# Moving the stages behind VectorE one to three slots later in a slot-ordered gated DeltaNet kernel

## The chip, the cores and the metric

The kernel runs on all 8 cores of one Trainium2 chip. Every core runs the same program on its own data: two new streams of 4096 frames and four running streams of 32 frames. Nothing is exchanged between cores. The metric is the device time of one execution in microseconds, that of the slowest core. On each core five engines work from queues of their own, in order: TensorE (PE), VectorE (DVE), ScalarE (ACT), GpSimd (POOL) and SyncE (SP), which here only issues DMAs. They wait for each other by semaphores.

## What is computed

One layer with a sandwich norm. The hidden width is 1024, the projection has 4104 columns.

```python
h    = RMSNorm_pre(x)
proj = h @ w_in      # [B_a | C_a | X_a | Z_a | q k v | Z_g | a_dec | b_beta]
y_a  = B_a * conv3_causal(C_a * X_a) * silu(Z_a)
q,k,v = silu(conv4_causal(qkv_pre)); q, k L2-normalised      # 4 heads x 128
g = -exp(A_log) * softplus(a_dec + dt_bias); beta = sigmoid(b_beta)
S_t = exp(g_t) (I - beta_t k_t k_t^T) S_{t-1} + beta_t k_t v_t^T
o_t = q_t^T S_t / sqrt(dk)
y_g = RMSNorm_head(o) * silu(Z_g)
y   = x + RMSNorm_post(concat(y_a, y_g) @ w_out)
```

The outputs are y, the last rows that the two convolutions need next time, and the last state S. The recurrence is evaluated in tiles of 128 frames: within a tile a unit lower triangular matrix is inverted, and the state S goes from tile to tile.

## The kernel before, in words

**Tiles and blocks.** A core works through 33 blocks. Block 0 is the four short streams (one tile of 128 rows), every other block is 256 frames of a stream (two tiles), so there are 65 tiles. The projection is done by block, the recurrence and the output projection by tile.

**The order of the work** is written out once, by `stage_order` (line 68). It gives each stage a slot and a rank, and sorts all of them by slot, then rank. Every engine walks the same sorted list and issues its own part of each stage. So a stage's place in the list fixes its place in the queue of every engine that it uses, its waits included. A tile has 19 slots (`SLOTS`), a block 38. Projection stages have fixed places: sixteen pairs of half chunks (`mm`, eight matmuls of 256 columns each, line 538), the evictions of their banks (`qev`, `gev`, `zev`, `cev` on ACT, `xev`, `bev` on DVE), and for each of the six q/k/v pairs of chunks the history copy `hin` and the first tap `tap` of the convolution on POOL (line 1079), the other three taps `conv` on DVE in two halves of three instructions each (line 894), and `silu` on ACT (line 766). The two banks pP are a ring: a job starts when the job two before it has been evicted.

**The stages of a tile's recurrence**, with the engine that runs each:

- `kv`, `kk`, `kq` (PE): transposes of k and v, k·kᵀ and k·qᵀ. `kk` (line 592) needs the last level of the tile before, as they share the bank pG[2].
- `ksq` (ACT), `nrm` (DVE, then POOL): sum of squares of k (`ssk`, line 931), `kdec` (936), `nb` and `nbp` (940, 944). POOL's part makes `nk` and `sk` (1127, 1131).
- `q0` (DVE, 950 and 953), `q0t` (PE, 607), `p0` (ACT, 793), `attn` (DVE, 957 and 962).
- Seven levels of doubling. `lv` is on PE: products for pm (620) and qm (624), and the sum (630), which from level 2 on needs the sum before. `lve` is the eviction: ACT copies pm (797) and qm (800), DVE adds the sum (967).
- The state step: `s1` (PE) reads the state for k (649) and for q (653), `re` is r on DVE (974) and ov on ACT (806), `s2` (PE, 660) needs r, `z` (ACT, 812), `s3` (PE, 674 and 678), `os` (DVE, 991 and 996), `sbf` (POOL, 1141) casts the state for the next tile.
- The output: `osq` (ACT), `osr` (DVE, 1007), `ff` (POOL, the power at 1150 and the product at 1154), `fin` (PE, 695), `mix` (DVE, 1017), `out` (PE, 707, twice), `ysq` (ACT, 823), `yrs` (POOL, 1157 to 1164), `yn` (DVE, 1024), `yadd` (POOL, 1168), `yst` (the store, SP).

Stages of three tiles are under way at once. With slots counted from the start of a block's first q pair (slot 0), the levels of one tile, the output of the tile before and the convolutions interleave. Two more names used below: `gts` (POOL, 1122), a masked copy that `q0` needs, and `qsq` (POOL, 1118), the squares of q. `gg` (DVE, 871 and 874) makes the log gates, `tiny` (PE, 561 to 563) their sums, `egx` (ACT, 744) their exponentials, once in a block. `hb` (DVE, 856), `xt` (PE, 529) and `hT` (ACT, 728) prepare the next block's normalised input. `xconv` (DVE, 916) and `xtap` (POOL, 1092) are the short convolution of group A. `dec` (PE, 569 and 571) and `dexp` (ACT) make the decay matrices.

Of the kernel before, what the change touches and what calls it, by code (L numbers as in the profile page):

```python
# [147 lines left out]
def build_program(n_pseq=2, seq_len=4096, n_sseq=4, s_len=32):  # L148
# [82 lines left out]
    with es:  # L231
# [284 lines left out]
        def _(e):  # L516
            w = Once(e)
            w.wait_ge(s["ident"], 4)
            for st, i, x in order:
# [32 lines left out]
                elif st == "tiny":  # L552
# [80 lines left out]
                elif st == "s1":  # L633
                    qk = qkvT[block_of(t) % 2]
                    w.wait_ge(s["mix"], t)
                    w.wait_ge(s["yn"], 2 * t)
                    if t == 0:
                        w.wait_ge(s["sbs"], 1)
                        for c, out, sem in ((4, pG[3], "s1k"), (0, pO[0], "s1q")):
                            for h in HS:  # L640
                                for q in range(4):
                                    r0 = 32 * q
                                    ins = e.matmul(heads(out)[r0:r0 + 32, h, :], lhsT=qk[:, c + h, r0:r0 + 32],
                                                   rhs=Sbf_s[:, 4 * q + h, :], start=True, stop=True)
                            ins.then_inc(s[sem], 1)
                    else:
                        w.wait_ge(s["sbf"], t)
                        for h in HS:
                            ins = e.matmul(heads(pG[3])[:, h, :], lhsT=qk[:, 4 + h, cols(t)], rhs=Sbf[:, h, :],
                                           start=True, stop=True)  # L650
                        ins.then_inc(s["s1k"], 1)
                        for h in HS:
                            ins = e.matmul(heads(pO[0])[:, h, :], lhsT=qk[:, h, cols(t)], rhs=Sbf[:, h, :],
                                           start=True, stop=True)
                        ins.then_inc(s["s1q"], 1)
# [563 lines left out]
```

## Time and profile before

| | us |
|---|---|
| median of 3 runs | 2559.94 (2551.41 to 2562.81) |
| the profiled execution | 2549.61 |
| its span, slowest core (5) | 2548.0 |
| spans of all cores | 2521.3 to 2548.0 |
| PE, DVE, ACT, POOL busy on core 5 | 1933.3, 1793.1, 1295.6, 1163.5 |
| mean granted TensorE clock, core 5 | 0.903 of 2.4 GHz |

The profile shows one execution. Times are microseconds from the first instruction of the core. A row of a timeline gives start and duration of a group of like instructions, its engine and line, what it writes and reads, the count, and in brackets how long the engine had been idle before it and what ended the wait. A row's duration reaches to the end of the last instruction's pipeline, so the next row starts some 0.1 to 0.2 us before it ends.

### The profile page before, as it was taken

How to read it: one execution, taken by the hardware profiler on the slowest of the kernel's cores; microseconds unless marked ns; L12 is line 12 of the kernel's file. 1: busy time of each engine (PE TensorE's matmuls, PEld its weight loads, DVE VectorE, ACT ScalarE, POOL GpSimd, SP SyncE). 2: the span in 40 equal slices, each digit the busy share in tenths (PEclk: the TensorE clock that was granted, in tenths of full speed). 3: DMA queues.
4: the chain of work that ended last, by engine and by line, in shares of the span. 5: the costliest groups of instructions: out<-in, count | busy, mean ns of one | idle time of the engine just before them, and what ended most of it. 6: DMA issues, size and time to landing. Idle time of an engine off the chain costs nothing.

```text
span 2548.0 us, 60095 instructions; the slowest of 8 cores (2521.3 to 2548.0 us)
## 1 busy us (share of the span) xinstructions
PE 1933.3 (76%) x18689; PEld 1550.1 (61%) x18689; DVE 1793.1 (70%) x3923; ACT 1295.6 (51%) x2743; POOL 1163.5 (46%) x1876
## 2 busy tenths in 40 slices
PE   0240788888888888888877888888888888888864
PEld 0130566676666666666665667666666666666743
DVE  0320777777777777777766777788777777777764
ACT  0110455665555555555554555555566555555533
POOL 0010455454555555455543545455555455554533
PEclk9865889999999999999997989999999999999886
DMA  5798311111111111111134111111111111111071
GB/s 71 198 83 1 92 59 51 51 39 47 51 39 47 51 48 37 51 51 51 51 35 34 55 51 35 51 51 51 51 51 48 38 51 46 39 51 51 18 33 47
DMA packets 106774, 131.16 MB, mean 51 GB/s; under 512 B 70880, under 2 KB 76128, under 8 KB 106464
## 3 DMA queue, kind: packets, MB, share of 16 engines
q1 hardware_dynamic: 106464, 127.33, 23.8%
q8 instruction: 158, 2.59, 0.4%
q14 instruction: 152, 1.25, 0.2%
HBM read 91.52 MB, written 35.79 MB: 50 GB/s over the span
## 4 chain that ended last, share of the span: by engine, by line
PE 43%; DVE 20%; issue 16%; SPq 6%; POOL 4%; ACT 4%; DMA 3%; another core or an unknown queue 1%; DVEq 1%; ACTq 0%; POOLq 0%
PE ps_pP L538 18%; PE ps_pO L707 9%; DVE sb_accq L894 6%; SPq L478 3%; DMA sb_xres<-w_in 3%; PE ps_pG L620 3%; PE ps_pG L630 2%; PE ps_pP L569 2%; PE ps_pG L624 2%; DVE sb_yt L1024 2%; DVE sb_qm L950 2%; DVE sb_rv L974 1%; POOL sb_GTs L1122 1%; DVE sb_S L991 1%
## 5 line engine op out<-in xcount | busy, mean ns | idle before, releaser
L538 PE MATMUL ps_pP<-sb_hT,sb_w_in_bf 128*128 128x256 bf16 (+1 forms) x8448 | 1115.2, 284 | 129.2 <-DVE sb_w_in_bf L850 74.1
L538 PEld LDWEIGHTS ps_pP<-sb_hT,sb_w_in_bf 128*128 128x128 bf16 x8448 | 827.2, 103 | 264.6 <-issue 139.5
L894 DVE SCALAR_TENSOR_TENSOR sb_accq<-sb_pre,sb_cqw_t,sb_accq 128x256 f32<-128x256 f32 (+1 forms) x1188 | 593.6, 555 | 107.2 <-POOL sb_accq L1079 106.7
L967 DVE TENSOR_TENSOR sb_tm<-ps_pG,sb_tm 128x512 bf16<-128x512 f32 x390 | 268.0, 687 | 236.7 <-PE ps_pG L630 224.7
L797 ACT CAST sb_pm<-ps_pG 128x512 bf16<-128x512 f32 x390 | 227.9, 584 | 152.1 <-PE ps_pG L620 151.9
L1079 POOL TENSOR_SCALAR sb_accq<-sb_pre,sb_cqw_t 128x256 f32<-128x256 f32 (+1 forms) x396 | 197.1, 510 | 229.3 <-ACT sb_pre L759 226.7
L766 ACT ACTIVATE sb_qkvT<-sb_accq 128x512 bf16<-128x512 f32 (+1 forms) x198 | 123.7, 625 | 298.1 <-DVE sb_accq L894 298.0
L800 ACT CAST sb_qm<-ps_pG 128x512 bf16<-128x512 f32 x325 | 194.8, 599 | 0.0
L759 ACT COPY sb_pre<-ps_pP 128x512 f32<-128x512 f32 (+1 forms) x198 | 114.4, 578 | 152.6 <-PE ps_pP L538 148.9
L620 PE MATMUL ps_pG<-sb_pm,sb_qm 128*128 128x128 bf16 x1560 | 154.3, 222 | 35.3 <-ACT sb_qm L800 20.6
L630 PE MATMUL ps_pG<-sb_tm,sb_pm 128*128 128x128 bf16 x1560 | 152.0, 220 | 31.2 <-DVE sb_tm L967 31.2
L1168 POOL TENSOR_TENSOR sb_xres<-sb_yt,sb_xres 128x1024 f32<-128x1024 f32 x65 | 160.0, 2461 | 6.9 <-DVE sb_yt L1024 6.9
L620 PEld LDWEIGHTS ps_pG<-sb_pm,sb_qm 128*128 128x128 bf16 x1560 | 114.6, 100 | 76.9 <-issue 64.6
L916 DVE SCALAR_TENSOR_TENSOR sb_acc<-sb_ua,sb_caw_t,sb_acc 128x256 f32<-128x256 f32 (+1 forms) x264 | 111.7, 485 | 64.8 <-POOL sb_acc L1092 64.5
L1157 POOL TENSOR_TENSOR sb_ss2s<-sb_ss 128x1 f32<-128x1 f32 x65 | 13.2, 202 | 303.5 <-ACT sb_sqf L823 303.5
L812 ACT ACTIVATE sb_zv<-ps_pG,sb_nbp 128x128 bf16<-128x128 f32 x260 | 74.9, 385 | 142.2 <-PE ps_pG L660 133.6
L823 ACT ACTIVATE sb_sqf<-ps_pO 128x512 f32<-128x512 f32 x130 | 78.7, 605 | 131.9 <-PE ps_pO L707 127.0
L707 PE MATMUL ps_pO<-sb_w_out_bf,sb_mixA 128*128 128x512 bf16 x520 | 136.3, 385 | 1.3 <-DVE sb_mixG L1017 1.2
L707 PE MATMUL ps_pO<-sb_w_out_bf,sb_mixG 128*128 128x512 bf16 x520 | 135.0, 382 | 0.0
L630 PEld LDWEIGHTS ps_pG<-sb_tm,sb_pm 128*128 128x128 bf16 x1560 | 105.0, 98 | 39.8 <-issue 35.8
L624 PE MATMUL ps_pG<-sb_qm,sb_pm 128*128 128x128 bf16 x1300 | 128.7, 223 | 0.0
L1150 POOL TENSOR_TENSOR sb_ff<-sb_fb,sb_pw 128x4 f32<-128x4 f32 x65 | 78.3, 1205 | 109.3 <-DVE sb_fb L1011 109.3
(144 smaller groups left out, 3506.7 us busy)
## 6 DMA issues: line engine op xcount, KB each, us to landing
sb_xt<-xp SPq DMA_DIRECT2D x32, 1024.0 KB, 5.0
sb_xres<-xp SPq DMA_DIRECT2D x64, 512.0 KB, 4.2
yp<-sb_xres SPq DMA_DIRECT2D x64, 512.0 KB, 2.9
sb_xres<-w_in SPq DMA_DIRECT2D x22, 512.0 KB, 7.6
sb_yt<-w_in SPq DMA_DIRECT2D x10, 512.0 KB, 7.6
sb_xres<-w_out SPq DMA_DIRECT2D x5, 512.0 KB, 18.2
sb_yt<-w_out SPq DMA_DIRECT2D x3, 512.0 KB, 6.9
sb_xres<-sg SPq DMA_DIRECT2D x4, 256.0 KB, 3.9
```

The source lines that it names most:

```text
L538: ins = e.matmul(bank(kind, b, k)[:, hf * nt(b):(hf + 1) * nt(b)], lhsT=w_in_bf[:, kk, c * 128:(c + 1) * 128], rhs=hT[b % 2][:, kk, 0:nt(b ...
L620: ins = e.matmul(heads(pG[0])[:, h, :], lhsT=qp[:, h, :], rhs=pp[:, h, :], start=True, stop=True)
L624: ins = e.matmul(heads(pG[1])[:, h, :], lhsT=pp[:, h, :], rhs=qp[:, h, :], start=True, stop=True)
L630: ins = e.matmul(heads(pG[2])[:, h, :], lhsT=pp[:, h, :], rhs=tsum(t, x - 1)[:, h, :], start=True, stop=True)
L707: ins = e.matmul(pO[x][:], lhsT=lhsT, rhs=w_out_bf[:, k, x * 512:(x + 1) * 512], start=k == 0, stop=k == 7)
L766: e.activation(out=qkvT[b % 2][:, c0:c0 + 2, 0:nt(b)], in_=accq[n % 3][:, 0:2 * nt(b)].rearrange("p (c l) -> p c l", c=2), func=AF.Silu).t ...
L797: e.copy(out=pm[x % 2][:], in_=heads(pG[0])).then_inc(s["lpe"], 1)
L800: e.copy(out=qm[x % 2][:], in_=heads(pG[1])).then_inc(s["lqe"], 1)
L894: e.scalar_tensor_tensor(out=av[:, c], in0=pv[:, c, :, j:j + ln], scalar=cqw_t[:, c0 + c, j:j + 1], in1=av[:, c], op0=ALU.mult, op1=ALU.ad ...
L967: e.tensor_tensor(out=tsum(t, x)[:], in0=heads(pG[2]), in1=tsum(t, x - 1)[:], op=ALU.add).then_inc(s["lte"], 1)
L1079: e.tensor_scalar(out=av[:, c], in0=pv[:, c, :, 0:ln], scalar1=cqw_t[:, c0 + c, 0:1], scalar2=0.0, op0=ALU.mult, op1=ALU.add).then_inc(s[" ...
L1168: e.tensor_tensor(out=xres[:, t % 2, :], in0=yt[:], in1=xres[:, t % 2, :], op=ALU.add).then_inc(s["yadd"], 1)
```

## The change

In `stage_order` the stages of a tile's recurrence move. `a` is the slot where the tile's preparation starts and `c` is `a` + 19:

- `kk` from a+1 to a+2, `q0` and `kq` from a+3 to a+4, `attn` and `q0t` from a+4 to a+5, `p0` from a+5 to a+6, each level and its eviction one slot later.
- `s1` is cut into `s1k` (c+1) and `s1q` (c+3), `re` into `r` (c+2, DVE) and `ov` (c+4, ACT). `s2` moves from c+3 to c+4, `z` from c+4 to c+5, `s3` from c+5 to c+7, `os` from c+6 to c+8, `sbf` from c+7 to c+9.
- `osq`, `osr`, `ff`, `fin`, `mix`, `out`, `ysq`, `yrs`, `yn`, `yadd` and `yst` are two slots later; `yn` also goes from rank 4 to rank 0.
- `tiny` makes the gate sums of both tiles of a block with three matmuls instead of six. The helper `gate` reads the new layout.

The projection, the convolutions, `hb`, `xt`, `hT`, `qsq`, `gts`, `nrm`, `kv` and `ksq` keep their slots. No instruction of the recurrence is added.

```diff
-        add(72 + 1, 1, "s3x", 0)
-        add(72 + 2, 1, "osx", 0)
-        add(72 + 4, 8, "so", 0)
+        add(75, 1, "s3x", 0)
+        add(76, 1, "osx", 0)
+        add(78, 8, "so", 0)
...
-        for slot, rank, stage in ((-2, 7, "qsq"), (-1, 7, "gts"), (0, 2, "kv"), (1, 2, "kk"), (1, 2, "ksq"), (1, 2, "fa"),
-                                  (2, 2, "nrm"), (3, 2, "q0"), (3, 2, "kq"), (4, 2, "attn"), (4, 2, "q0t"), (5, 2, "p0")):
+        for slot, rank, stage in ((-2, 7, "qsq"), (-1, 7, "gts"), (0, 2, "kv"), (2, 2, "kk"), (1, 2, "ksq"), (1, 2, "fa"),
+                                  (2, 2, "nrm"), (4, 2, "q0"), (4, 2, "kq"), (5, 2, "attn"), (5, 2, "q0t"), (6, 2, "p0")):
             add(a + slot, rank, stage, t)
         for v in range(1, NLEV + 1):
-            add(a + 4 + 2 * v, 2, "lv", t, v)
-            add(a + 5 + 2 * v, 2, "lve", t, v)
+            add(a + 5 + 2 * v, 2, "lv", t, v)
+            add(a + 6 + 2 * v, 2, "lve", t, v)
         c = a + SLOTS
-        for slot, rank, stage in ((1, 1, "s1"), (2, 1, "re"), (3, 1, "s2"), (4, 1, "z"), (5, 1, "s3"),
-                                  (6, 1, "os"), (7, 1, "sbf"), (7, 3, "osq"), (8, 3, "osr"), (9, 3, "ff"), (11, 3, "fin"),
-                                  (12, 3, "mix"), (16, 3, "yrs"), (17, 4, "yn")):
+        for slot, rank, stage in ((1, 1, "s1k"), (2, 1, "r"), (3, 1, "s1q"), (4, 1, "s2"), (4, 1, "ov"), (5, 1, "z"),
+                                  (7, 1, "s3"), (8, 1, "os"), (9, 1, "sbf"), (9, 3, "osq"), (10, 3, "osr"), (11, 3, "ff"),
+                                  (13, 3, "fin"), (14, 3, "mix"), (18, 3, "yrs"), (19, 0, "yn")):
             add(c + slot, rank, stage, t)
         add(c + (4 if t else 20), 8, "xres", t)
-        add(c + (18 if t else 24), 7, "yadd", t)
-        add(c + (19 if t else 25), 8, "yst", t)
+        add(c + (20 if t else 26), 7, "yadd", t)
+        add(c + (21 if t else 27), 8, "yst", t)
         for x in range(2):
-            add(c + 13 + x, 5, "out", t, x)
-            add(c + 14 + x, 3, "ysq", t, x)
+            add(c + 15 + x, 5, "out", t, x)
+            add(c + 16 + x, 3, "ysq", t, x)
...
-                    out, n = bank(st, b, x), 16 if b == 0 else 4
-                    for j in range(ntile(b)):
-                        g, o = gt[b % 2][:, j, :], 12 * j
-                        e.matmul(out[:, o:o + 4], lhsT=mi, rhs=g, start=True, stop=True)
-                        e.matmul(out[:, o + 4:o + 8], lhsT=sl, rhs=g, start=True, stop=True)
-                        ins = e.matmul(out[:, o + 8:o + 8 + n], lhsT=cs(C_ONE), rhs=gseg[:] if b == 0 else g,
-                                       start=True, stop=True)
-                    ins.then_inc(s["ring"], 1)
+                    out, n = bank(st, b, x), 4 * ntile(b)
+                    g = gt[b % 2][:, 0:ntile(b), :].rearrange("p j h -> p (j h)")
+                    e.matmul(out[:, 0:n], lhsT=mi, rhs=g, start=True, stop=True)
+                    e.matmul(out[:, n:2 * n], lhsT=sl, rhs=g, start=True, stop=True)
+                    e.matmul(out[:, 2 * n:24], lhsT=cs(C_ONE), rhs=gseg[:] if b == 0 else g, start=True,
+                             stop=True).then_inc(s["ring"], 1)
...
-                elif st == "s1":
+                elif st in ("s1k", "s1q"):
                     qk = qkvT[block_of(t) % 2]
-                    w.wait_ge(s["mix"], t)
-                    w.wait_ge(s["yn"], 2 * t)
...
+                    c, out = (4, pG[3]) if st == "s1k" else (0, pO[0])
+                    if st == "s1k":
+                        w.wait_ge(s["mix"], t)
+                        if t == 0:
+                            w.wait_ge(s["sbs"], 1)
+                        else:
+                            w.wait_ge(s["sbf"], t)
                     else:
-                        w.wait_ge(s["sbf"], t)
...
+                        w.wait_ge(s["yn"], 2 * t)
+                    for h in HS:
...
+                            ins = e.matmul(heads(out)[:, h, :], lhsT=qk[:, c + h, cols(t)], rhs=Sbf[:, h, :],
                                            start=True, stop=True)
...
+                    ins.then_inc(s[st], 1)
...
-                elif st == "re":
+                elif st == "ov":
...
-                elif st == "re":
+                elif st == "r":
```

The order that results around the places where the prediction argues, in slots of a block (t is the block's first tile in the levels, t-1 the tile before):

| slot | DVE before | DVE after | POOL after |
|---|---|---|---|
| 7 | lve6[t-1], yn | | tap 1, qsq[t] |
| 8 | conv 1a | lve6[t-1], conv 1a | yrs, hin 2, gts[t] |
| 9 | lve7[t-1], conv 1b | yn, conv 1b | |
| 10 | fa[t] | lve7[t-1], fa[t] | yadd |
| 11 | r[t-1], nrm[t] | r[t-1], nrm[t] | nrm[t], tap 2 |
| 12 | q0[t], conv 2a | conv 2a | xrs, hin 3 |
| 13 | attn[t], conv 2b | q0[t], conv 2b | |
| 14 | hb 0 | attn[t], hb 0 | |
| 15, 16 | os[t-1], conv 3a | conv 3a | tap 3 |
| 17 | osr, hb 1, conv 3b | os[t-1], hb 1, conv 3b | hin 4 |
| 18, 19 | lve2[t] | lve2[t], osr[t-1] | sbf |
| 20 | lve3 | | ff, tap 4 |
| 21 | mix, conv 4a | lve3, conv 4a | |
| 22 | lve4, conv 4b | conv 4b | |
| 23 | abe | lve4, abe, mix | tap 5 |

## Rows read from the trace of the kernel before

**Rows 1.** Page, part 2: granted TensorE clock in 40 slices, tenths of full speed.

```profile
PEclk9865889999999999999997989999999999999886
```

**Rows 2.** Line 744, once a block, between 370 and 1210 us.

```profile
L744 ACT ACTIVATE sb_eg<-ps_pP x13: 190/190/191, 374.4 to 1201.4; 128x24 f32<-128x24 f32 x13
```

**Rows 3.** Waits of PE, 400 to 2400 us: total, times, longest.

```profile
PE ps_pG L660 <- DVE sb_rv L974: 109.1, 56, 3.6
PE ps_pG L592 <- DVE sb_tm L967: 51.6, 29, 2.7
```

**Rows 4.** Timeline of PE over one block: start, duration, group, idle before.

```profile
1012.60 1.91 PE L538 MATMUL ps_pP<-sb_hT,sb_w_in_bf 128*128 128x256 bf16 x16
...
1014.57 0.39 PE L630 MATMUL ps_pG<-sb_tm,sb_pm 128*128 128x128 bf16 x4
...
1034.88 3.44 PE L538 MATMUL ps_pP<-sb_hT,sb_w_in_bf 128*128 128x256 bf16 x16 [1.05 <-ACT sb_sza L780]
...
1038.74 0.39 PE L630 MATMUL ps_pG<-sb_tm,sb_pm 128*128 128x128 bf16 x4
...
1048.54 0.39 PE L630 MATMUL ps_pG<-sb_tm,sb_pm 128*128 128x128 bf16 x4
...
1058.89 0.55 PE L660 MATMUL ps_pG<-sb_rv,sb_tm 128*128 128x128 bf16 x4 [3.28 <-DVE sb_rv L974]
...
1060.46 0.54 PE L561 MATMUL ps_pP<-sb_gt,sb_cst 128*128 128x4 f32 x2
...
1062.99 0.59 PE L607 MATMUL ps_pG<-sb_ident,sb_qm 128*128 128x128 bf16 x4
...
1072.54 0.39 PE L630 MATMUL ps_pG<-sb_tm,sb_pm 128*128 128x128 bf16 x4
```

**Rows 5.** Timeline of DVE over the same block.

```profile
1015.74 1.40 DVE L1024 SCALAR_TENSOR_TENSOR sb_yt<-ps_pO,sb_rstd,sb_lnpost_bc 128x512 f32<-128x512 f32 x2
1017.06 3.60 DVE L894 SCALAR_TENSOR_TENSOR sb_accq<-sb_pre,sb_cqw_t,sb_accq 128x256 f32<-128x256 f32 x3
...
1023.88 0.67 DVE L931 TENSOR_REDUCE sb_ssk<-sb_sqf 128x4 f32<-128x512 f32 x1
...
1025.39 0.18 DVE L944 RECIPROCAL sb_nbp<-sb_nb 128x4 f32<-128x4 f32 x1 [0.17 <-ACT sb_zv L812]
...
1027.32 1.26 DVE L894 SCALAR_TENSOR_TENSOR sb_accq<-sb_pre,sb_cqw_t,sb_accq 128x256 f32<-128x256 f32 x3
...
1034.67 0.67 DVE L1007 TENSOR_REDUCE sb_sso<-sb_sqf 128x4 f32<-128x512 f32 x1
...
1036.37 1.27 DVE L894 SCALAR_TENSOR_TENSOR sb_accq<-sb_pre,sb_cqw_t,sb_accq 128x256 f32<-128x256 f32 x3
1037.56 0.68 DVE L967 TENSOR_TENSOR sb_tm<-ps_pG,sb_tm 128x512 bf16<-128x512 f32 x1
...
1056.03 1.67 DVE L916 SCALAR_TENSOR_TENSOR sb_acc<-sb_ua,sb_caw_t,sb_acc 128x256 f32<-128x256 f32 x4 [2.15 <-POOL sb_acc L1092]
```

**Rows 6.** Timeline of POOL over the same block.

```profile
1017.77 2.60 POOL L1168 TENSOR_TENSOR sb_xres<-sb_yt,sb_xres 128x1024 f32<-128x1024 f32 x1
1020.34 1.44 POOL L1122 TENSOR_TENSOR sb_GTs<-sb_GTi,sb_cst 128x512 f32<-128x512 f32 x1
...
1026.20 0.93 POOL L1079 TENSOR_SCALAR sb_accq<-sb_pre,sb_cqw_t 128x256 f32<-128x256 f32 x2
...
1035.97 1.35 POOL L1150 TENSOR_TENSOR sb_ff<-sb_fb,sb_pw 128x4 f32<-128x4 f32 x1 [1.96 <-DVE sb_fb L1011]
1037.58 1.04 POOL L1154 TENSOR_TENSOR sb_rr<-sb_ov,sb_ff 128x512 bf16<-128x512 f32 x1 [0.27 <-POOL sb_ff L1150]
```

**Rows 7.** Timeline of ACT over the same block.

```profile
1037.73 0.63 ACT L766 ACTIVATE sb_qkvT<-sb_accq 128x512 bf16<-128x512 f32 x1 [1.12 <-DVE sb_accq L894]
1038.95 0.59 ACT L797 CAST sb_pm<-ps_pG 128x512 bf16<-128x512 f32 x1
...
1039.90 1.05 ACT L728 COPY sb_hT<-ps_pP 128x1024 bf16<-128x1024 bf16 x1
```

More of the change, by code:

```diff
@@ L337, in over_cols, with gate @@
             return c.unsqueeze(2).to_broadcast([128, 4, 128])
-        def gate(t):
-            o = 12 * ((t + 1) % 2) if t else 0
-            return eg[block_of(t) % 3], o
+        def gate(t, kind, n=4):
+            b = block_of(t)
+            o = 4 * (kind * ntile(b) + tj(t))
+            return eg[b % 3][:, o:o + n]
         def egb(t):
-            g, o = gate(t)
-            return g[:, o:o + 4]
+            return gate(t, 0)
         def ekd(t):
-            g, o = gate(t)
-            return g[:, o + 4:o + 8]
+            return gate(t, 1)
         def egl(t, n):
-            g, o = gate(t)
-            return g[:, o + 8 + n:o + 9 + n]
+            return gate(t, 2, 16 if t == 0 else 4)[:, n:n + 1]
         def tj(t):
@@ L632, in _ @@
                         ins.then_inc(s["lvt"], 1)
-                elif st == "s1":
+                elif st in ("s1k", "s1q"):
                     qk = qkvT[block_of(t) % 2]
-                    w.wait_ge(s["mix"], t)
-                    w.wait_ge(s["yn"], 2 * t)
[L637 to L645, printed above, removed]
-                    else:
-                        w.wait_ge(s["sbf"], t)
-                        for h in HS:
-                            ins = e.matmul(heads(pG[3])[:, h, :], lhsT=qk[:, 4 + h, cols(t)], rhs=Sbf[:, h, :],
-                                           start=True, stop=True)
[L651 to L655, printed above, removed]
@@ new lines, in _ @@
+                    c, out = (4, pG[3]) if st == "s1k" else (0, pO[0])
[5 more added lines that the diff above has]
+                            w.wait_ge(s["sbf"], t)
+                    else:
+                        w.wait_ge(s["yn"], 2 * t)
+                    for h in HS:
+                        if t == 0:
+                            for q in range(4):
+                                r0 = 32 * q
+                                ins = e.matmul(heads(out)[r0:r0 + 32, h, :], lhsT=qk[:, c + h, r0:r0 + 32],
+                                               rhs=Sbf_s[:, 4 * q + h, :], start=True, stop=True)
+                        else:
+                            ins = e.matmul(heads(out)[:, h, :], lhsT=qk[:, c + h, cols(t)], rhs=Sbf[:, h, :],
+                                           start=True, stop=True)
```

## The prediction

> **What bounds the kernel now.** I read the granted clock first, then the period, then PE's waits, then the timelines of one block, engine by engine. The clock in the 40 slices stays at 9 tenths after the start, so the body is no story of a cold TensorE [rows 1]. The once-a-block line runs from 374.4 to 1201.4 us in 12 intervals: 68.9 us a block, and 30 such blocks make most of the span [rows 2]. PE waits for r in 56 of 57 tiles, 1.95 us each, and `kk` waits for the last level sum once a block, 1.8 us [rows 3]. So PE is held up by DVE, but only at the joint between two tiles. That is where the timelines matter.
>
> I cut a block at the starts of the level-3 and level-6 sums (line 630) [rows 4]:
> - joint into the block's second tile, J1: level 6 at 1014.57 to level 3 at 1038.74, 24.2 us;
> - levels 3 to 6 of that tile, L1: to 1048.54, 9.8 us;
> - joint into the next block's first tile, J2: to 1072.54, 24.0 us;
> - levels 3 to 6 there, L2: the rest of the 68.9 us, 10.9 us.
>
> In L1 and L2 PE runs without a gap and sets the time. In the joints DVE works nearly back to back: its queue from 1015.74 to the level-2 sum at 1037.56 has idle spots of 0.2 us [rows 5]. In J2 it also idles 2.15 us, since POOL's `xtap` stands behind `yadd` and `gts`, and PE then sits 3.28 us before s2 [rows 4, 5]. **A joint is as long as DVE's queue between level 6 and level 2**, so what decides is not how far a consumer has been moved on PE but which DVE instructions now stand ahead of it, and what those wait for.
>
> **Unit costs.** PE: 16 projection matmuls and one level group (4608 columns) take 1014.57 - 1012.60 = 1.97 us, 0.43 ns a column: a half chunk 0.87, a level group 0.22, a half of `out` 1.73. At the lower level of the clock a half chunk takes 1.7 (3.44 for two) [rows 4]. DVE: conv half 1.2, yn 1.32 (start to start), a level sum or another 512-column pass 0.6, four 128-column passes 1.05. From ssk's start to the end of nbp it is 1.7 [rows 5]. POOL: yadd 2.4 to 2.6, gts 1.3, the pair of taps 0.93 [rows 6].
>
> **POOL holds DVE up.** The conv half at 1017.06 took 3.60 us instead of 1.26, and its end at 1020.6 is the end of yadd (1017.77 + 2.60 = 1020.37) plus one last instruction [rows 5, 6]. So a conv instruction that meets a large two-operand pass on POOL stands until that pass is over. The Trainium skill (SBUF — State Buffer, "Who interferes with whom") has it that a DVE instruction with two SBUF inputs contends with a GpSimd instruction that reads SBUF, the loser blocking for the whole instruction. The trace agrees for yadd, but by the rule the short powers would lock too, and beside ff's power (1035.97, 1.35 us) the conv half at 1036.37 took its plain 1.27 [rows 5, 6]. By the rule the power for the next block's norm would add up to 0.7 us a block to the sum below, by the row nothing; I take nothing.
>
> **J1 after the change**, in us from the start of the level-6 sum. Level-6 sum on DVE 0.56 to 1.16 (PE's group of 0.39 and the hand-over, about 0.6 in all, stand between PE's start and DVE's). Next now stands conv 1a (before: yn). rstd2 is ready at about 1.4: before, yn could start at 1015.74 - 1014.57 = 1.2, and out, ysq and POOL's tap 1 and qsq stand in nearly the same distance now. Then gts starts at 1.5, ahead of yadd, and lasts to 2.8: it stops the second conv instruction, and conv 1a ends at 3.6 instead of 2.4. yn to 4.95; yadd runs 5.0 to 7.4 and meets conv 1b, which ends at 8.3 (its price: 0 to 2.6; I take 2.2, from the 3.60 row). Level-7 sum 8.9, fa, r 10.0 (before 9.3, as the next start is 1023.88), ssk and kdec 11.2, nbp 11.6. PE reaches `kk` at 4.8 and stands 4 us until the level-7 sum; this costs nothing by itself, DVE is the later one. **New stall one:** conv 2a now stands ahead of q0 and needs tap 2, which on POOL stands behind `nrm`. Ssk's start to tap 2's end is 1027.13 - 1023.88 = 3.25 us, to nbp's end 1.7 [rows 5, 6]: DVE idles 1.4 us (before, q0 and t0 filled it). conv 2a 14.2, q0 and t0 15.8, conv 2b 17.0, vs and attn 18.2, hb 18.9, conv 3a 20.1, the state and ov 21.7, hb 22.4, conv 3b 23.6, level-2 sum 24.2. Before it was 1037.56 + 0.68 - 1014.57 = 23.7, with osr in it (about 1.0, start of the reduce at 1034.67), which now follows. **New stall two:** on ACT silu 3 (slot 18) now stands ahead of level 2's copies (slot 19) and waits for conv 3b: 23.7 + 0.54 + 0.95 to 1.1 = 25.3 [rows 7]. Level 3's sum starts at 25.8, against 24.2: **+1.6**.
>
> **L1 after.** Level 4 starts at 2.25 instead of about 2.0: level 3's copies stand behind qev 4 and hT (1.0). **New stall three:** osr, now after the level-2 sum, lets the power start only at -0.7 (taken back from the level-3 sum). Power and product last to 1.7 (1037.58 + 1.04 - 1035.97 = 2.65, less 0.25 for the shorter power), tap 4 to 2.6, conv 4a and 4b to 5.0, and the level-4 sum, now behind both, to 5.6. PE, with nothing but 2.2 us of work after level 4 at 2.9, stands until level 5's sum at 5.8 and then until mix (abe 0.24, mix 0.7) at 6.7. Then out 1.73, half chunk 0.87, out 1.73, half chunk 0.87, level group: level 6's sum at 12.2, against 9.8: **+2.4**, of which 0.87 is a half chunk that was in J1 before.
>
> **J2 after.** Level-6 sum to 1.2, xev to 2.1, yn waits for rstd2 (ysq, then silu 5, qsq, yrs on POOL) until 2.8, level-7 sum 4.75, gg 5.2. POOL: gts to 4.1, xtap 5.0, then yadd to 7.4, which holds xconv: 9.0 (before 1056.03 + 1.67 - 1048.54 = 9.2). r 10.05, s2 10.2, against 1058.89 - 1048.54 = 10.35. So the 2.15 us of idle are exchanged for xev and yn ahead of the level-7 sum and for the lock. PE still stands over 3 us there and falls to the lower clock. `tiny` took 1062.99 - 1060.46 = 2.5 us at that level between kq and q0t; now it is half as many matmuls and lies in the stall, a gain of up to 2.5. But bev (0.65) comes ahead of q0, and s3 behind dec 0 (1.1 us). Kdec 11.3, q0t 14.4, x chunk 16.5, dec 17.9, s3 18.3, level 1 18.8, dec 19.9, chunk, level 2, chunk, chunk, level 3's sum 23.6, against 24.0: **-0.4**. As J2 with its phase of the clock varies (24.0 to 24.7), I allow -1.1.
>
> **L2 after:** the order within it is the same, and bev and osr are done in time: 10.7 to 10.9, **0**.
>
> **Sum.** 25.8 + 12.2 + 23.6 + 10.8 = 72.4 us a block, against 68.9 to 69.0: +3.4. Times 30 blocks: +102 us. The last tile ends two slots later with nothing beside it, some 3 us. From the profiled execution's 2549.6 (its span of 2548.0 and 1.6 around it) that is 2655; the median of the runs shown stands 10 above the profiled one, so 2660 us by the median. The other stages (the state step, the stores, s3x, osx) have over 3 us between tiles and cost nothing; if the state step's extra slots were felt, they'd be felt in J2, at 0.6 us a block at most. SP's loads for xres are issued 15 slots before yadd.
>
> Bounds. The lock's price on conv 1a and 1b, 0 to 3.8 of 3.4 taken: if nothing met, J1 is 1.6 to 3 shorter. Stall three, 0 to 2.4. On the other side, PE's longer stands in J1 (4 us before kk, 2.4 before level 3) may bring the lower clock into L1: 3.4 us of it cost 1.7 at half speed [rows 4]. So a block changes by +1.5 to +5.5: 2605 to 2730 is the likeliest case's own range.
>
> **Rivals.**
> - *The distance pays* (other side). PE's waits for r and for the level sum, 160.7 us over 29 blocks, 5.5 a block [rows 3], go because each consumer stands a slot further off, and with the 3.28 us stand the lower clock goes too. For it: half of these waits end while DVE works on something else that is needed later. Against it: the stand moves to the next DVE result. It decides if stalls one to three cost under 1 us together. A third to a whole of 5.5 us gone, times 30: 2560 - 55 to 2560 - 165, some 2460. Chance 0.2.
> - *It evens out*: J1 and L1 lose 1 to 2 us, J2 wins as much by tiny and the missing low clock: within 13 us of 2560. Chance 0.08.
> - *The clock makes it worse*: two more stretches of low clock a block on PE-bound work, +3.4 on the forecast's 3.4: 2660 + 100 = 2760. Speaks for it: the stand of 4 us. Against: the one of 1.8 us before kk [rows 3] leaves the slices at 9 tenths [rows 1]. Chance 0.1.
> - *Forecast*: chance 0.62.
>
> The range 2540 to 2735 leaves out most of the first rival and of the third. A kernel of this spread can't tell less than 0.5% (13 us) from no change. Faster 0.2, same 0.08, slower 0.72.
>
> **What would show it.** In the profile after: the once-a-block line at intervals of 72 us; in J1, PE before `kk` idle for 3 to 4 us (before 1.7), DVE idle 1.4 us before conv 2a with POOL's tap as releaser, a conv half of 3 us right after yn; silu 3 on ACT directly ahead of level 2's copies, and level 3 late; in L1, PE waiting for the level-4 sum or for mix, for 1.5 us and more; in J2, s2 waiting about as long as before. Wrong it would be if kk's and r's waits shrink and no new one stands before levels 3 and 5.

## The result and the profile after

The changed kernel takes 2710.4 us (median of four runs, 2701.3 to 2728.2) against 2559.9 us for the kernel before on the same chip: a ratio of 1.060, interval 1.054 to 1.066. It is 150 us slower. The forecast was 2660 us: the sign and the place were right, the size was a third short. In some executions the cores of one die show a lower granted clock and take some per cent longer; the ratios leave them out.

The page of the changed kernel, slowest core: its span, the engines' busy times, the granted clock in 40 slices.

```profile
span 2699.8 us, 59711 instructions; the slowest of 8 cores (2666.2 to 2699.8 us)
...
PE 1956.8 (72%) x18497; PEld 1529.6 (57%) x18497; DVE 1836.8 (68%) x3923; ACT 1317.1 (49%) x2743; POOL 1152.9 (43%) x1876
...
PEclk9755998889999899998888888998999898899886
```

17 of the 40 slices now read 8, where 6 did before [rows 1]. The page gives no reason yet, so I cut the body as the prediction does, at the starts of the level-3 and level-6 sums, now line 626. Means over the blocks outside the sequence boundary, us, slowest core of each profiled run. The last column is the time in a block with the granted clock at its lower level, 1.2 GHz.

| | L2 | J1 | L1 | J2 | block | at 1.2 GHz |
|---|---|---|---|---|---|---|
| before | 10.70 | 23.99 | 9.81 | 24.44 | 68.94 | 8.6 |
| forecast | 10.8 | 25.8 | 12.2 | 23.6 | 72.4 | |
| after | 10.77 | 26.26 | 13.67 | 23.46 | 74.16 | 12.6 |

5.2 us a block times 30 blocks is 157 us, against 152 between the two profiled executions (2701.3 and 2549.6). So the four stretches account for all of it.

PE's waits of the changed kernel, 400 to 2500 us (total, times, longest); the first and third line answer to [rows 3].

```profile
PE ps_pG L588 <- DVE sb_tm L961: 123.9, 56, 3.9
PE ps_pG L616 <- ACT sb_qm L794: 65.0, 29, 2.3
PE ps_pG L654 <- DVE sb_rv L968: 49.0, 27, 1.8
PE ps_pG L603 <- DVE sb_qm L944: 47.2, 28, 3.1
...
PE ps_pO L701 <- DVE sb_mixG L1011: 14.1, 28, 0.6
```

The wait for r fell from 109.1 us to 49.0, and `kk`'s rose from 51.6 us to 123.9. Two were small before, 11.9 us in 29 times and 10.9 us in 27 over 400 to 2400 us: level 3's products wait for ACT's copy, and `q0t` for q0 (`sb_qm`), now 65.0 and 47.2 us. The same two in the kernel before:

```profile
PE ps_pG L620 <- ACT sb_qm L800: 11.9, 29, 0.4
PE ps_pG L607 <- DVE sb_qm L950: 10.9, 27, 0.7
```

How much of these is price the timelines must say. PE in one J1 and L1 (start, duration, group, idle before):

```profile
993.78 0.39 PE L626 MATMUL ps_pG<-sb_tm,sb_pm 128*128 128x128 bf16 x4
...
1002.58 0.38 PE L588 MATMUL ps_pG<-sb_qkvT 128*128 128x128 bf16 x4 [3.92 <-DVE sb_tm L961]
...
1009.30 0.38 PE L603 MATMUL ps_pG<-sb_ident,sb_qm 128*128 128x128 bf16 x4 [1.39 <-DVE sb_qm L944]
...
1019.54 0.38 PE L616 MATMUL ps_pG<-sb_pm,sb_qm 128*128 128x128 bf16 x4 [2.26 <-ACT sb_qm L794]
...
1019.98 0.44 PE L626 MATMUL ps_pG<-sb_tm,sb_pm 128*128 128x128 bf16 x4
1020.21 3.57 PE L536 MATMUL ps_pP<-sb_hT,sb_w_in_bf 128*128 128x256 bf16 x16
...
1032.42 0.39 PE L626 MATMUL ps_pG<-sb_tm,sb_pm 128*128 128x128 bf16 x4
```

J1 is 1019.98 - 993.78 = 26.2 us. `kk` stands 3.92 us, as forecast (4), but DVE's queue shows what is late. DVE over the same joint, answering to [rows 5]:

```profile
994.96 2.29 DVE L888 SCALAR_TENSOR_TENSOR sb_accq<-sb_pre,sb_cqw_t,sb_accq 128x256 f32<-128x256 f32 x3
997.16 1.40 DVE L1018 SCALAR_TENSOR_TENSOR sb_yt<-ps_pO,sb_rstd,sb_lnpost_bc 128x512 f32<-128x512 f32 x2
998.48 3.35 DVE L888 SCALAR_TENSOR_TENSOR sb_accq<-sb_pre,sb_cqw_t,sb_accq 128x256 f32<-128x256 f32 x3
...
1006.84 1.27 DVE L888 SCALAR_TENSOR_TENSOR sb_accq<-sb_pre,sb_cqw_t,sb_accq 128x256 f32<-128x256 f32 x3 [1.70 <-POOL sb_accq L1073]
1008.03 1.12 DVE L944 SCALAR_TENSOR_TENSOR sb_qm<-ps_pG,sb_nbp,sb_GTs 128x128 bf16<-128x128 f32 x4
```

Conv 1a takes 2.29 us beside `gts`, conv 1b 3.35 beside `yadd`, and conv 2a stands 1.70 us for POOL's tap while q0, which needs nothing of it, waits behind. POOL holds these three:

```profile
995.47 1.49 POOL L1116 TENSOR_TENSOR sb_GTs<-sb_GTi,sb_cst 128x512 f32<-128x512 f32 x1
...
998.77 2.38 POOL L1162 TENSOR_TENSOR sb_xres<-sb_yt,sb_xres 128x1024 f32<-128x1024 f32 x1 [1.80 <-DVE sb_yt L1018]
...
1005.78 0.94 POOL L1073 TENSOR_SCALAR sb_accq<-sb_pre,sb_cqw_t 128x256 f32<-128x256 f32 x2
```

L1 comes in two lengths in one run: 14.48 us in 16 blocks of the 27 read, 12.1 to 12.9 in the other 11 (on the eight cores, 7 to 16 blocks are of the long kind). Nearly every L1 has one stretch of 3.4 us at the lower clock; where it lies differs. Above, the lower clock (3.57 us for 16 matmuls, where 1.91 is plain) falls just after level 3, beside DVE's wait for tap 4, and that L1 has 12.44 us. In a block of the other kind PE first stands 1.72 us for level 4's sum, and the lower clock then falls into `out`. PE there:

```profile
1237.38 1.91 PE L536 MATMUL ps_pP<-sb_hT,sb_w_in_bf 128*128 128x256 bf16 x16
...
1243.62 0.38 PE L626 MATMUL ps_pG<-sb_tm,sb_pm 128*128 128x128 bf16 x4 [1.72 <-DVE sb_tm L961]
1244.53 1.02 PE L701 MATMUL ps_pO<-sb_w_out_bf,sb_mixA 128*128 128x512 bf16 x4 [0.53 <-DVE sb_mixG L1011]
1245.39 1.83 PE L701 MATMUL ps_pO<-sb_w_out_bf,sb_mixG 128*128 128x512 bf16 x4
1247.02 1.91 PE L536 MATMUL ps_pP<-sb_hT,sb_w_in_bf 128*128 128x256 bf16 x8
```

In `out` PE stands for nobody after the 0.53 us for `mix`, so half speed is paid: two groups at 1.83 and 1.91 us against 1.03 and 1.04, and the stretch is 2.0 us longer.

### The profile page after: what moved, and what is told of

The parts are those of the page before. It is cut to its first block, busy times and chain, and to the rows that moved or that the text cites. A ratio compares the mean times of both kernels' runs of the same rounds, so it can differ in the third digit from the quotient of the medians.

```text
span 2699.8 us, 59711 instructions; the slowest of 8 cores (2666.2 to 2699.8 us)
## 1 busy us (share of the span) xinstructions
PE 1956.8 (72%) x18497; PEld 1529.6 (57%) x18497; DVE 1836.8 (68%) x3923; ACT 1317.1 (49%) x2743; POOL 1152.9 (43%) x1876
## 4 chain that ended last, share of the span: by engine, by line
PE 33%; DVE 26%; issue 21%; POOL 6%; SPq 5%; DMA 4%; ACT 2%; DVEq 1%; another core or an unknown queue 1%; POOLq 1%; ACTq 0%
PE ps_pP L536 15%; PE ps_pO L701 9%; DVE sb_accq L888 7%; DVE sb_rv L968 3%; PE ps_pP L565 2%; DVE sb_tm L961 2%; POOL sb_accq L1073 2%; SPq L476 2%; DMA sb_xres<-w_in 2%; DVE sb_yt L1018 2%; PE ps_pG L616 2%; DVE sb_hb L850 2%; PE ps_pG L626 1%; PE ps_pG L620 1%; DVEq L431 1%
## 5 line engine op out<-in xcount | busy, mean ns | idle before, releaser
L536 PE MATMUL ps_pP<-sb_hT,sb_w_in_bf 128*128 128x256 bf16 (+1 forms) x8448 | 1171.7, 292 | 89.2 <-DVE sb_w_in_bf L844 57.5
L536 PEld LDWEIGHTS ps_pP<-sb_hT,sb_w_in_bf 128*128 128x128 bf16 x8448 | 849.7, 106 | 273.7 <-issue 123.7
L888 DVE SCALAR_TENSOR_TENSOR sb_accq<-sb_pre,sb_cqw_t,sb_accq 128x256 f32<-128x256 f32 (+1 forms) x1188 | 603.7, 565 | 214.4 <-POOL sb_accq L1073 214.1
L1073 POOL TENSOR_SCALAR sb_accq<-sb_pre,sb_cqw_t 128x256 f32<-128x256 f32 (+1 forms) x396 | 208.4, 539 | 243.3 <-ACT sb_pre L753 233.2
L1112 POOL TENSOR_TENSOR sb_qsq<-sb_qkvT 128x512 bf16<-128x512 bf16 x65 | 68.2, 1049 | 284.2 <-ACT sb_qkvT L760 284.2
L1162 POOL TENSOR_TENSOR sb_xres<-sb_yt,sb_xres 128x1024 f32<-128x1024 f32 x65 | 154.2, 2373 | 56.7 <-DVE sb_yt L1018 56.7
L1144 POOL TENSOR_TENSOR sb_ff<-sb_fb,sb_pw 128x4 f32<-128x4 f32 x65 | 65.8, 1012 | 223.7 <-DVE sb_fb L1005 223.7
L701 PE MATMUL ps_pO<-sb_w_out_bf,sb_mixG 128*128 128x512 bf16 x520 | 151.0, 418 | 0.0
L588 PE MATMUL ps_pG<-sb_qkvT 128*128 128x128 bf16 x260 | 28.2, 236 | 132.8 <-DVE sb_tm L961 132.3
L1018 DVE SCALAR_TENSOR_TENSOR sb_yt<-ps_pO,sb_rstd,sb_lnpost_bc 128x512 f32<-128x512 f32 x130 | 91.2, 742 | 39.0 <-POOL sb_rstd L1158 39.0
```

The lines of the kernel that those rows point to most:

```text
L536: ins = e.matmul(bank(kind, b, k)[:, hf * nt(b):(hf + 1) * nt(b)], lhsT=w_in_bf[:, kk, c * 128:(c + 1) * 128], rhs=hT[b % 2][:, kk, 0:nt(b ...
L701: ins = e.matmul(pO[x][:], lhsT=lhsT, rhs=w_out_bf[:, k, x * 512:(x + 1) * 512], start=k == 0, stop=k == 7)
L888: e.scalar_tensor_tensor(out=av[:, c], in0=pv[:, c, :, j:j + ln], scalar=cqw_t[:, c0 + c, j:j + 1], in1=av[:, c], op0=ALU.mult, op1=ALU.ad ...
L1018: e.scalar_tensor_tensor(out=half(yt, k, 512), in0=pO[k][:], scalar=rstd2[t % 2][:, 0:1], in1=half(lnpost_bc, k, 512), op0=ALU.mult, op1=A ...
L1073: e.tensor_scalar(out=av[:, c], in0=pv[:, c, :, 0:ln], scalar1=cqw_t[:, c0 + c, 0:1], scalar2=0.0, op0=ALU.mult, op1=ALU.add).then_inc(s[" ...
L1162: e.tensor_tensor(out=xres[:, t % 2, :], in0=yt[:], in1=xres[:, t % 2, :], op=ALU.add).then_inc(s["yadd"], 1)
```

## The experiments

My theory: three orders in the queues cost the time (conv 2a ahead of q0; silu 3 ahead of level 2's copies; ff, and so tap 4 and the convs behind it, late), and POOL's two passes lock conv 1a and 1b; the moves of the back half are harmless or a gain. The rivals: the front half's distances themselves cost, or the back half's, or the clock decides. Ratios are against the kernel before on the same chip. Medians from different chips are not to be compared.

**Front half alone.** On the kernel before:

```diff
-        (1, 2, "kk"), ... (3, 2, "q0"), (3, 2, "kq"), (4, 2, "attn"), (4, 2, "q0t"), (5, 2, "p0")
+        (2, 2, "kk"), ... (4, 2, "q0"), (4, 2, "kq"), (5, 2, "attn"), (5, 2, "q0t"), (6, 2, "p0")
-            add(a + 4 + 2 * v, 2, "lv", t, v)
-            add(a + 5 + 2 * v, 2, "lve", t, v)
+            add(a + 5 + 2 * v, 2, "lv", t, v)
+            add(a + 6 + 2 * v, 2, "lve", t, v)
```

> The kernel before with only the first half of the move: kk, q0, kq, attn, q0t, p0 and all levels one slot later; the state step, the output and the gate sums stay as before. Theory (DVE's and ACT's queue order): conv 2a now stands ahead of q0 and waits 1.4 to 1.7 us for a tap behind nrm, and silu 3 stands ahead of level 2's copies (1.1 us); yn comes before the level-6 sum (0.5 us). The power chain still comes ahead of tap 4 early enough. About +3 us a block: 2650 us. Rival (the low clock in the levels after the joint is what costs, and comes from PE's long stand before kk, which needs both halves): under +1 us a block, 2560 to 2590. Rival (either half carries half of the loss): 2635.

Measured: four runs from 2621.9 to 2732.8 us against a median of 2543.4. There is no ratio; the fastest, with all its cores at a granted clock of 0.885 to 0.893, is 3.1% slower. The slowest core of the profiled execution had a clock of 0.853, so I read cores 6 and 7 (0.886 and 0.889): 10.70, 27.24, 10.23, 23.49 = 71.66, which is +2.7 a block where I expected about +3. J1 has the loss (+3.25).

**Back half alone.** On the changed kernel, the same lines put back as before.

> The changed kernel with the first half undone: kk, q0, kq, attn, q0t, p0 and the levels at their old slots; the split state read, the later state step and output and the short gate sums stay. Theory: neither conv 2a nor silu 3 stands in the way; only the power chain ahead of tap 4 costs (1 us), gts meets conv 1a (0.6 us), and osr has left the joint (-1.0), gate sums -1. About -0.5 us a block, +-1.5: 2545 us (2500 to 2590). Rival (both halves carry the loss alike): 2635. Rival (it is the later output: osr, ff, mix, out): 2660 and more.

Measured: 1.052 (1.045 to 1.058), 2677.5 us. My theory missed here: I took the back half for free. Stretches: 9.12, 24.69, 11.85, 27.25 = 72.91. PE in its J2, then DVE in L1:

```profile
1037.47 0.59 PE L597 MATMUL ps_pG<-sb_qkvT 128*128 128x128 bf16 x4 [3.83 <-DVE sb_kdec L930]
...
1039.09 0.59 PE L654 MATMUL ps_pG<-sb_rv,sb_tm 128*128 128x128 bf16 x4
```

```profile
1015.89 1.28 DVE L888 SCALAR_TENSOR_TENSOR sb_accq<-sb_pre,sb_cqw_t,sb_accq 128x256 f32<-128x256 f32 x3 [2.85 <-POOL sb_accq L1073]
```

With s2 moved later and `kq` left where it was, `kq` is the first to stand; the gate sums and s2, which need nothing of it, fall behind its 3.83 us and run at the lower clock: J2 +2.8. And ff stands late: 2.85 us before conv 4a. So each half costs by itself, and in the full change the front's moves mend one of the back's faults (`kq` behind s2) while they add faults of their own. They are not additive: 2.7 and 4.0 us a block alone, 5.2 together. That the front's moves mend `kq` behind s2 is read from the order of the queues; no run moves `kq` alone.

**Conv 2a behind q0.** On the changed kernel:

```diff
-            add(x0 + s + 4, 6, "conv", b, (i, 0))
+            add(x0 + s + (5 if i == 2 else 4), 6, "conv", b, (i, 0))
```

> The changed kernel with conv 2a one slot later, so that it stands behind q0 on DVE. Theory: the idle 1.7 us before conv 2a goes, as q0 and t0 fill it; the joint into the second tile shrinks by 1.5 us, 30 blocks: 2710 - 45 = 2665 us, if the low clock stays as it is. Rival (the clock decides the length of the levels after the joint, whatever stands on DVE): within 15 us of 2710.

Measured: 1.035 (1.030 to 1.040). Stretches 10.77, 24.70, 12.26, 23.83 = 71.56: J1 is 1.56 us shorter, against 1.70 of idle removed. Stall one is real. L1 fell by 1.4 as well, which I had not expected: 24 of the 27 blocks read have 12.05 to 12.8 us. There is not less of the lower clock but more (mean granted clock 0.869, against 0.883 in the full change); it lies elsewhere in the block.

**Tap 4 ahead of ff, both tiles.** On the changed kernel:

```diff
-                                  (7, 1, "sbf"), ... (10, 3, "osr"), (11, 3, "ff"),
+                                  (7, 1, "sbf"), ... (10, 3, "osr"), (11, 6, "ff"),
```

> The changed kernel with ff at rank 6 of its slot, so that tap 4 goes ahead of the power chain on POOL. Theory: conv 4a no longer waits for osr, power and product; PE's wait for the level-4 sum and for mix goes (up to 1.9 us of the second tile's levels): 2710 - 30 to - 57 = 2653 to 2680 us. Rival (in most blocks the low clock, not the DVE queue, sets these levels): the stretch stays at 14.5 us in the low-clock blocks, 2700 to 2715.

Measured: 1.068 (1.064 to 1.073), no gain. Stretches 12.77, 26.41, 11.82, 23.44. L1 fell by 1.9 as the theory had it, and L2 rose by 2.0: in the other tile the new rank put ff behind the product for mixA, and PE waited for `rr` instead. That was my edit's fault, not the theory's, hence the next one.

**The same for the block's second level tile alone.** On the changed kernel:

```diff
-            add(c + slot, rank, stage, t)
+            add(c + slot, 6 if stage == "ff" and t % 2 else rank, stage, t)
```

> The changed kernel with ff at rank 6 only in the tile whose ff shares a slot with tap 4. In the run that did it for both tiles the second tile's levels shrank by 1.9 us as expected, but the first tile's grew by 2.0, where ff now stood behind mixA's product. Theory (each stretch goes by its own queue order): L1 11.8 us and L2 back at 10.8: -1.9 us a block against the changed kernel, ratio to the kernel before 1.035 to 1.045 (from 1.060). Rival (the period is held by something else, what one stretch gains the next gives back, as in that run): ratio 1.055 to 1.065.

Measured: 1.035 (1.029 to 1.040). Stretches 10.77, 26.20, 11.90, 22.98 = 71.85. L1 fell by 1.8, J2 by 0.5, nothing else moved. Stall three is real. Against the short L1 of the changed kernel, 12.4 us, this is 0.5; against the long one, 14.48, it is 2.6. L1 has 3.1 us at 1.2 GHz on average here too, but the stretch starts within a microsecond of level 3 and never lies in `out`, and no L1 outside the sequence boundary is longer than 12.0 us. So most of what stall three costs comes by way of where the lower clock falls.

**Silu 3 behind level 2's copies.** On the changed kernel:

```diff
-            add(x0 + s + 6, 6, "silu", b, i)
+            add(x0 + s + (7 if i == 3 else 6), 6, "silu", b, i)
```

> The changed kernel with silu 3 one slot later, behind level 2's copies on ACT. Theory: level 3's products start 1.1 us earlier and its sum 1.5, so J1 goes from 26.3 to 24.8; but the power chain still paces tap 4 and the level-4 sum from DVE's osr, so L1 takes most of it back: ratio to before 1.050 to 1.060. Rival (ACT's order is itself a bottleneck): the full 1.5 us a block, ratio 1.040.

Measured: 1.071 (1.065 to 1.077), slower than the full change. Stretches 10.77, 24.66, 15.89, 23.64 = 74.96. J1 lost the 1.6 us, and L1 took 2.2 back. DVE at the same conv of L1, first in the changed kernel (the block of the second L1 shown above), then in this one:

```profile
1240.05 2.83 DVE L888 SCALAR_TENSOR_TENSOR sb_accq<-sb_pre,sb_cqw_t,sb_accq 128x256 f32<-128x256 f32 x6 [1.64 <-POOL sb_accq L1073]
```

```profile
1055.23 0.69 DVE L961 TENSOR_TENSOR sb_tm<-ps_pG,sb_tm 128x512 bf16<-128x512 f32 x1
1058.76 2.82 DVE L888 SCALAR_TENSOR_TENSOR sb_accq<-sb_pre,sb_cqw_t,sb_accq 128x256 f32<-128x256 f32 x6 [2.84 <-POOL sb_accq L1073]
```

From the start of their J1 (1211.03 and 1029.70) both convs start after 29.0 us. The stall before them grew from 1.64 to 2.84: level 3 came 1.6 us earlier and then stood for the same level-4 sum. Tap 4 hangs on osr and ff, which hang on nothing that silu 3 holds. J1 and L1 together are 40.6 us in both, in blocks with the lower clock in `out`; here 26 of the 27 blocks read have an L1 of about 16 us with it there, in the full change 16 of 27, and that is the 0.8 us by which this kernel is worse. Stalls two and three lie side by side: mending two alone only lengthens three. (I had expected 1.050 to 1.060; that it would be slower than the full change I had not seen.)

**All three orders mended.** The edits of the conv, the silu and the one-tile ff together.

> The changed kernel with all three orders mended: conv 2a behind q0, silu 3 behind level 2's copies, tap 4 ahead of ff in the one tile. Theory: J1 -1.5 -1.4, L1 -1.9 and the low clock there: together 4.8 to 5.5 us of the 5.2 us a block that the change costs, ratio to before 0.99 to 1.01. Rival (the orders are symptoms, DVE's work between the levels or the low clock sets the period): no better than 1.035, what the conv 2a edit alone gave.

Measured: 0.998 (0.992 to 1.004): every later slot, the split of the state's read and the joint gate sums are kept, and the loss is gone. Stretches 10.77, 22.95, 11.82, 22.92 = 68.46, at 1.2 GHz 8.3 us a block (8.6 before), none of it in L1. The loss is gone as a balance: L1 is still 2.0 us longer than before (0.87 of it the half chunk that was in J1), and the joints are 1.0 and 1.5 us shorter. PE's waits in it, 400 to 2400 us:

```profile
PE ps_pG L588 <- DVE sb_tm L961: 124.4, 57, 4.1
...
PE ps_pG L654 <- DVE sb_rv L968: 50.8, 28, 1.8
...
PE ps_pG L616 <- ACT sb_qm L794: 12.5, 29, 1.7
```

`kk` waits as long as in the slow kernel (123.9 there). The largest wait on the list is in a kernel that loses nothing; the one for ACT's copy, half as large, has gone with the loss.

**Yadd out of the joint.** On the changed kernel, yadd five slots later and behind the rest of its slot; then the same slots on the kernel before (from c + 18 and c + 24):

```diff
-        add(c + (20 if t else 26), 7, "yadd", t)
+        add(c + (25 if t else 31), 8, "yadd", t)
```

> The changed kernel with yadd (and the store behind it) five slots later, where DVE reads PSUM (hb, state update). Theory (POOL's 2.4 us pass holds conv 1b in J1 and the gates and xconv in J2): conv 1b takes 1.3 instead of 3.3 us, ne 0.15 instead of 2.3: J1 -2.0, J2 -2.1 and some low clock: ratio to before 0.99 to 1.01. Rival (no lock, conv is slow for another reason, or the stall only moves to the place where yadd now lies): 1.05 to 1.06.

> The kernel before with yadd (and the store) seven slots later, at c+25; nothing else. Theory (the lock and the queue behind yadd cost both joints): conv 1a 1.3 instead of 3.6 us, xtap no longer behind yadd, so DVE's 2.15 us of idle before xconv goes: J1 -2.3, J2 -2.4 or more with the low clock: ratio 0.93 to 0.95. Rival (PE's waits only move to the next DVE result): 0.98 to 1.0.

Measured: 1.024 (1.016 to 1.031) on the changed kernel, 0.990 (0.986 to 0.994) on the one before. I had expected 0.99 to 1.01 and 0.93 to 0.95, and missed both. J2 fell by 3.2 and 1.9 us, about as expected; J1 stayed in the one and grew by 1.1 in the other. DVE and POOL in J1 of the first:

```profile
1054.98 1.26 DVE L888 SCALAR_TENSOR_TENSOR sb_accq<-sb_pre,sb_cqw_t,sb_accq 128x256 f32<-128x256 f32 x3
...
1064.22 3.36 DVE L888 SCALAR_TENSOR_TENSOR sb_accq<-sb_pre,sb_cqw_t,sb_accq 128x256 f32<-128x256 f32 x3
```

```profile
1064.32 2.59 POOL L1162 TENSOR_TENSOR sb_xres<-sb_yt,sb_xres 128x1024 f32<-128x1024 f32 x1
```

Conv 1b is at its plain 1.26, and conv 2b now has the lock. The price moved with the pass. In the kernel before, it also made hb late, and PE fell to the lower clock in the middle of the joint:

```profile
1010.24 0.61 PE L529 MATMUL ps_pP<-sb_ident,sb_hb 128*128 128x128 bf16 x8 [2.67 <-DVE sb_hb L856]
...
1013.13 3.57 PE L538 MATMUL ps_pP<-sb_hT,sb_w_in_bf 128*128 128x256 bf16 x16 [0.44 <-ACT sb_sza L780]
```

At 1.2 GHz it spends 13.4 us a block, and is 1% faster all the same.

**The gate sums alone.** On the kernel before, the new `tiny` step and the layout that `gate` reads, nothing else.

> The kernel before with only the gate sums of both tiles in three matmuls instead of six. Theory: 1.2 us less between kq and q0t in J2, at the low clock: ratio 0.98 to 0.99. Rival (q0 on DVE ends later than the sums anyway): 0.995 to 1.0.

Measured: 0.999 (0.997 to 1.001). 2539.7 us, stretches 10.70, 24.01, 9.81, 24.08. J2 is 0.4 us shorter in this execution, which would make 0.4% of the whole; the ratio doesn't confirm as much. Half as many small matmuls in a stretch where PE stands anyway are worth next to nothing, not the 1.2 us that I had expected.

**Yadd late and conv 3 late, on the kernel before:**

```diff
-            add(x0 + s + 4, 6, "conv", b, (i, 0))
-            add(x0 + s + 5, 6, "conv", b, (i, 1))
-            add(x0 + s + 6, 6, "silu", b, i)
+            add(x0 + s + (6 if i == 3 else 4), 6, "conv", b, (i, 0))
+            add(x0 + s + (8 if i == 3 else 5), 6, "conv", b, (i, 1))
+            add(x0 + s + (9 if i == 3 else 6), 6, "silu", b, i)
```

> The kernel before with yadd at c+25 and both halves of conv 3 behind the level-2 and level-3 sums (silu 3 with them), where DVE waits for PE. Theory (a joint is as long as DVE's queue between level 6 and level 2): J1 another 2.0 us shorter, L1 at most 0.5 longer: ratio 0.90 to 0.93. Rival (conv 4 and 5 and their silu come late and hold up the next joint): no better than with yadd alone.

Measured: 0.990 (0.986 to 0.994), no better than yadd alone, where I had expected 0.90 to 0.93: J1 24.72 against 25.09, L1 10.19 against 9.91. This was the plain test of "a joint is as long as DVE's queue": two conv halves (2.4 us) had left the queue ahead of level 2, and J1 fell by only 0.4. DVE in it:

```profile
1010.64 2.83 DVE L856 TENSOR_SCALAR sb_hb<-sb_xt,sb_rstd 128x1024 bf16<-128x1024 f32 x1
...
1021.48 0.69 DVE L967 TENSOR_TENSOR sb_tm<-ps_pG,sb_tm 128x512 bf16<-128x512 f32 x1 [1.13 <-PE ps_pG L630]
```

The first hb, now beside yadd, took 2.83 us, and after level 2 DVE waited 1.13 us for PE, which ran at the lower clock (3.57 us for the 16 matmuls there). So in this joint DVE's queue is not the limit alone.

**All mended, and yadd late.** The changed kernel with the three orders' edits and yadd's.

> The changed kernel with the three orders mended and yadd five slots later. Theory: the savings add up, 5 and 4 us a block: ratio to before 0.93 to 0.95, as good as the kernel before with yadd late or better, since PE waits less before s2. Rival: the changed slots cost by themselves (osr and the output behind the level-2 sum): 0.96 to 1.0.

Measured: 0.974 (0.969 to 0.979), 2475.0 us, faster than both kernels, and short of the 0.93 to 0.95 that I had expected. It is also ahead of yadd late on the kernel before (0.990 on the same chip, and the intervals don't meet): with yadd out of the way and the orders mended, the later slots do bring something. Which of them does is not shown. Stretches 10.84, 23.27, 11.81, 20.76 = 66.68. J2 has the gain, 2.2 us against the kernel with the orders alone. J1 still pays, DVE and then POOL:

```profile
937.61 2.68 DVE L850 TENSOR_SCALAR sb_hb<-sb_xt,sb_rstd 128x1024 bf16<-128x1024 f32 x1
...
943.03 0.83 DVE L850 TENSOR_SCALAR sb_hb<-sb_xt,sb_rstd 128x1024 bf16<-128x1024 f32 x1
```

```profile
937.40 2.34 POOL L1162 TENSOR_TENSOR sb_xres<-sb_yt,sb_xres 128x1024 f32<-128x1024 f32 x1
```

Now it is the first hb that meets yadd, 2.68 us instead of 0.83, and PE stands 1.78 us for it.

## Why the prediction was right, and where not

- **The frame held for this change.** In J1, from the start of the level-6 sum: conv 1a ended at 3.5 (forecast 3.6), yn at 4.8 (4.95), conv 1b at 8.1 (8.3), conv 2a at 14.3 (14.2). As a general rule it is too strong: with two conv halves taken out of the queue and yadd late, J1 fell by 0.4 us and not by 2.0, as PE's lower clock then set a part of it.
- **Stalls one, two and three** are there, each where it was put. One: 1.70 us (1.4), and J1 loses 1.56 with it. Two: level 3 stands 2.26 us for ACT, and J1 loses 1.60 without it. Three: L1 loses 1.8 without it. The kernel with all three mended is at 0.998, so on balance nothing else in the change costs, though single parts still do and are made up for (L1 +2.0, the joints -2.5; the lock on conv 1a and 1b is still there). That stalls two and three share their price I had not seen: alone, stall two's removal brings nothing.
- **J1's term was mis-sized**: +1.6 forecast, +2.3 measured. Of the 0.7, 0.45 is that level 3 came at 26.26 and not 25.8, the rest that the block read before (24.2) lay above the mean of its kind (23.99).
- **L1's term was mis-sized**, and this is most of the 50 us: +2.4 forecast, +3.9 measured. Blocks without the lower clock in `out` gave 12.1 to 12.9 against 12.2; those with it gave 14.48, and they are 16 of 27. I had named this (the lower clock in L1, 1.7 us for 3.4 us of it) and kept it out of the sum as a bound. That the short ones meet the forecast is partly luck: in the one shown the lower clock brings level 4 to 4.1 us after level 3, where the forecast had 2.25, and PE then hardly waits for DVE. What sends it into `out` is shown in part: without stall one the long L1 is in 2 blocks of 27, both at the sequence boundary, without stall three in none, without stall two in nearly all. The stands ahead of it (3.92, 1.39 and 2.26 us in one joint, where before `kk`'s longest was 2.7 [rows 3], and 1.72 in L1) went with it; that they cause it is argued from the order of the lines, and no run here takes the clock away by itself. The kernel with the orders mended keeps the 3.9 us stand before `kk`, spends 8.3 us a block at 1.2 GHz, and has no such L1; the stand before `kk` alone is thus not enough.
- **J2** came out at -1.0, between the forecast's -0.4 and the allowed -1.1. s2 started 10.3 us after the level-6 sum (forecast 10.2), but not by the steps named: yadd held the 8-column `ne` (2.33 us) and not xconv, and PE did not stand over 3 us before s2 but 0.40 before `kk`, 0.90 before the gate sums and 1.81 before s2. That the end agrees is partly luck: DVE was held until yadd's end, 7.4, whichever instruction met it. **L2** at +0.1, forecast 0.
- **The sum** has a slip: 2655 and the 10 us by which the median stands above the profiled execution make 2665, not 2660. It changes nothing in the reading.
- **The gate sums** were a step that missed: "a gain of up to 2.5" is nothing measurable by itself (0.999).
- **The distance pays**, the rival on the other side, rested on PE's waits [rows 3]. Those for r did halve. They were hardly time to be had: with the three orders mended and all distances kept, the joints are 2.5 us shorter, L1 is 2.0 longer, and the ratio 0.998 can't be told from 1. With yadd late on top the distances did bring something (0.974 against 0.990). **The clock makes it worse** was partly right: not two more such stretches a block but about one (12.6 us at 1.2 GHz against 8.6), and that one in PE-bound work in three blocks of five.

Left open: what the back half would do with a `kq` moved alone, and whether a place for yadd exists in J1 that meets neither a conv nor hb. Neither was tried.

## What to carry to other kernels

In a schedule of slots, a step that is moved later changes who stands directly ahead of whom on every engine; before running it, read off each in-order queue what now stands in front of the first instruction that was ready, and what that waits for. A wait's length in the list is no price: 124 us before `kk` stand in a kernel that lost nothing, 65 us for ACT's copy held J1 up by 1.6 us a block, and even those came free only together with the stall beside them. Mend a joint as a whole, and judge each edit by the stretches, where a gain in one and its return in the next can be told from no gain.

## What was not expected of the hardware

- One kernel had block periods from 71.8 to 75.5 us in one run, most of them near 75.2 and some near 72.0. Both kinds had 3.4 us at 1.2 GHz in L1. Where it fell beside a DVE-bound wait L1 took 12.44 us; where it fell into `out`, 14.48. The rest of the difference is in J2, which had 6.8 us at 1.2 GHz in the long blocks and 3.4 in the shortest.
- Less time at the lower clock is not the aim in itself: 13.4 us a block of it went with 0.990, 8.3 with 0.998.
- A VectorE operation with one tensor input can be locked out too. hb, a tensor_scalar, took 2.68 us beside yadd and 0.83 without, and the 8-column one for `ne` took 2.33 beside it in the changed kernel and 0.16 in the one with all mended and yadd late:

```profile
1037.53 2.33 DVE L865 TENSOR_SCALAR sb_ne<-sb_e 128x8 f32<-128x8 f32 x1
```

```profile
962.78 0.16 DVE L865 TENSOR_SCALAR sb_ne<-sb_e 128x8 f32<-128x8 f32 x1
```

The Trainium skill (SBUF — State Buffer, "Who interferes with whom") counts tensor_scalar among the operations that can take the pair of ports that VectorE shares with GpSimd, when its operands meet the conditions. The trace agrees in both cases, and I had priced the lock for the convs alone.
